# First and second expert rows of a hybrid decoder: landings counted on 24 shared semaphores instead of one per ring slot

## Chip, cores and metric

The kernel runs on one core of one Trainium2 chip. The metric is the device time in microseconds of one launch. Everything is float32.

## What is computed

Two residual layers over 272 tokens (16 meta tokens and 256 others) of width 1024: layer 0 mixes with sliding-window and latent attention, layer 1 with gated linear attention (GLA). Behind each mixer stands a retrieval step (PEER), and it is this step that the change touches:

```python
def block(xb):                                  # per token and each of 8 heads
    q = (xb @ w_query).reshape(tb, PEER_HEADS, 2, PEER_KEY_DIM // 2)
    s = jnp.einsum('thpd,pnd->thpn', q, sub_keys)
    top_s, top_i = lax.top_k(s, k)              # 16 of 128 keys in both halves
    ...                                         # best 16 of the 256 pairs -> idx, gate
    u = expert_u[idx]                           # first rows, 1024 wide
    act = jax.nn.gelu(jnp.einsum('thkd,td->thk', u, xb))
    w = (gate * act).astype(xb.dtype)
    return jnp.einsum('thk,thkd->td', w, expert_v[idx])   # second rows
```

There are 16384 experts per layer. For each (token, head) 16 of them are chosen, and for each chosen expert one row of `expert_u` (the **first row**) is multiplied with the token and one row of `expert_v` (the **second row**) is added with the weight that results.

## The kernel before

**Tiles.** The (token, head) pairs are cut into 33 tiles of 128 partitions (`TILES`; tile 0 holds the meta tokens, then 8 heads for each of 2 blocks of tokens in each of 2 layers). A tile g takes 16 first rows and 16 second rows, named (g, k) with k from 0 to 15. Each "row" is one indirect DMA that gathers one 4 KB row of the table into each of 128 partitions.

**Rings.** First rows go into `urow`, a ring of 7 slots (`U_RING`), second rows into `vrow`, a ring of 10 (`V_RING`). Before the change each slot has a semaphore of its own (`u_in`, `v_in`), to which the gather adds 16; `wait_landed` (L488) waits for 16 times the number of the slot's use.

**GpSimd (POOL)** issues all the gathers in one written order (`gather`, L595, issue at L603). For i from 2 to 32 it is: first row (i, k), then, directly behind it, second row (i-1, k-4), or (i-2, 12+k) for k under 4. Before a first row it waits until the dot product seven rows earlier has read its slot (`u_used`), before a second row until the second row ten earlier has been used (`v_mixed` or `v_added`).

**VectorE (DVE)** runs `dot(i, k)` (L1592) for k = 0 to 15: wait for the first row, multiply with the token and sum. Between the dots of a tile stand: behind dot (i, 1) `weigh(i-1)` (L1620), which makes the weights of the tile before from the gelu of its 16 dots, and `choose_keys(i+1)` (L1548 to L1560); behind dot (i, 4) `choose_experts(i+1)` (L1535 to L1584), which writes `idx`, from which POOL gathers the next tile. In tiles 16 and 24 the two choosing steps stand behind dots 9 and 11. In the tiles of the GLA mixer, pieces of the mixer stand between dots, and DVE adds three second rows of each tile itself (`add_second`, L1601), six dots behind their index.

**ScalarE (ACT)** makes the gelu (L1176) and a diagonal matrix from each weight (`diagonals`, L1187). **TensorE (PE)** multiplies the diagonal with the second row and sums in PSUM (`mix`, L882, 4 matmul instructions for a second row), and runs the mixer's projections and the scores of the next tiles between them. Every engine works strictly in the written order, so what is queued behind a waiting instruction waits as well.

Of the kernel before, what the change touches and what calls it, by code (L numbers as in the profile page):

```python
# [35 lines left out]
TOPK, N_KEYS, PH = 16, 128, 8  # L36
EXPERTS = N_KEYS * N_KEYS
U_RING, V_RING = 7, 10
# [6 lines left out]
TILES = len(GATHERED)  # L45
SHARE = (1, 5, 9)

LEAD = 4
ADD_BEHIND = LEAD + 2
GAIN_PART = 32  # L50

HEAD_GROUPS = ((0,), (1, 2, 3), (4, 5, 6, 7))

# [51 lines left out]
class Steps:  # L105
# [12 lines left out]
    def chain(self, ins):  # L118
        self.did(ins)
        self.settle()  # L120

def gain_units(n):
# [61 lines left out]
def build(nc, io):  # L186
    ctx = ExitStack()
    with ctx:
        def sb(name, shape, dt=F32):
            return ctx.enter_context(nc.sbuf_tensor(name, shape, dt))  # L190

        def sem(name):
            return ctx.enter_context(nc.semaphore(name))
# [15 lines left out]
        rows512 = sb("rows512", [48, 512])  # L209
        wgate, gain_rows = rows512[0:32, :], rows512[GAIN_PART:48, :]  # L210
        onorm = sb("onorm", [P, GV])

        def part(t, at, *shape):
            n = int(np.prod(shape))
            ap = t[:, at:at + n]
            if len(shape) == 1:
                return ap
            names = "abcd"[:len(shape)]
            return ap.rearrange(f"p ({' '.join(names)}) -> p {' '.join(names)}", **dict(zip(names, shape)))

        def const(name):
            at, w = CONST_AT[name]
            return con[:, at:at + w]
# [5 lines left out]
        def bk(n, a=0, b=512):  # L229
            return bank[:, n * 512 + a:n * 512 + b]  # L230
# [42 lines left out]
        urow = part(arena, 0, U_RING, D)  # L273
        vrow = part(arena, U_RING * D, V_RING, D)
# [14 lines left out]
        idx = sb("idx", [P, 4, TOPK], U32)  # L289
# [73 lines left out]
        silu_tanh = sem("silu_tanh")  # L363
        og_ready = sem("og_ready")
        den_ready = sem("den_ready")
        u_in = [sem(f"u_in{i}") for i in range(U_RING)]
        v_in = [sem(f"v_in{i}") for i in range(V_RING)]
        u_used = sem("u_used")
        v_mixed = sem("v_mixed")
        v_added = sem("v_added")  # L370
# [16 lines left out]
        def at_least(eng, semaphore, n):  # L387

            if not (isinstance(n, int) and n <= 0):
                eng.wait_ge(semaphore, n)  # L390
# [60 lines left out]
        def mixer_turn(i):  # L451

            for b, first in FIRST.items():
                if 0 <= i - first < len(SCALAR_AT):
                    return b, i - first
            return None, 0
# [13 lines left out]
        def wait_second_used(eng, g, k):  # L470

            if k in by_vector(g):
                eng.wait_ge(v_added, ADDED[g] + by_vector(g).index(k) + 1)
            else:
                eng.wait_ge(v_mixed, MIXED[g] + by_tensor(g).index(k) + 1)
# [4 lines left out]
        def v_slot(g, k):  # L480
            return (TOPK * g + k) % V_RING

        def wait_landed(eng, kind, g, k):

            landed, ring = ((u_in, U_RING), (v_in, V_RING))[kind]
            n = TOPK * g + k
            eng.wait_ge(landed[n % ring], 16 * (n // ring + 1))

        block = ctx.enter_context(nc.Block())

# [69 lines left out]
        @block.gpsimd  # L560
        def _(pool):
            n_root = [0]

            def root(ap_in, ap_out, w):

                n_root[0] += 1
                pool.wait_ge(norm_ms, n_root[0])
                nc.gpsimd.tensor_tensor(ap_out, ap_in, const("neghalf")[:, 0:w], ALU.pow).then_inc(norm_rs, 1)  # L568


            for t in (low[:, 0], q_all[:, 0], k_all[:, 0], q_all[:, 1:3, 0:HALF, HD:QD], k_all[:, 1:3, 0:HALF, HD:QD]):
                nc.gpsimd.memset(t, 0.0).then_inc(rows_zero, 1)
            pool.wait_ge(con_in, 16)
            root(small[:, 0:3], small[:, 3:6], 3)
            root(small[:, 6:12], small[:, 12:18], 6)

            def stage(hh, par):

                pool.wait_ge(transposed, hh + 1)
                pool.sem_inc(go["pool"], 1)  # L580
                nc.gpsimd.tensor_copy(q_stage[:, par], q_all[:, :, hh, :]).then_inc(staged, 1)  # L581
                nc.gpsimd.tensor_copy(k_stage[:, par], k_all[:, :, hh, :]).then_inc(staged, 1)

            for kind in range(2):
                pool.wait_ge(heads_ready, kind + 1)
                with pool.Fori(kind * HALF // 2, kind * HALF // 2 + HALF // 2) as j:
                    for par in range(2):
                        stage(2 * j + par, par)
            root(small[:, 0:1], small[:, 3:4], 1)


            def gather(kind, g, k):

                layer = GATHERED[g][0]
                n = TOPK * g + k  # L595
                if kind == 0:

                    at_least(pool, u_used, n - U_RING + 1)
                elif n >= V_RING:
                    wait_second_used(pool, (n - V_RING) // TOPK, (n - V_RING) % TOPK)  # L600
                table, ring, landed = ((io["peer_u"], urow, u_in), (io["peer_v"], vrow, v_in))[kind]
                slot = n % (U_RING, V_RING)[kind]
                nc.gpsimd.indirect_dma_start(  # L603
                    out=ring[:, slot, :], out_offset=None, in_=table.rearrange("l e d -> (l e) d"),
                    in_offset=bass.IndirectOffsetOnAxis(ap=idx[:, g % 4, k:k + 1], axis=0)).then_inc(landed[slot], 16)

            def chosen(g):
                pool.wait_ge(idx_ready, g + 1)

            def small_root(b):  # L610
                root(small[:, b:b + 1], small[:, 3 + b:4 + b], 1)

            chosen(0)
            for k in range(U_RING):
                gather(0, 0, k)
            small_root(1)
            for k in range(U_RING, TOPK):
                gather(0, 0, k)
            for k in range(8):
                gather(1, 0, k)  # L620
            chosen(1)
            for k in range(TOPK):
                gather(0, 1, k)
                if k < 8:
                    gather(1, 0, k + 8)
            for i in range(2, TILES + 1):
                full, turn = mixer_turn(i)
                if i < TILES:
                    chosen(i)
                for k in range(TOPK):  # L630
                    if i < TILES:
                        gather(0, i, k)
                    if k >= LEAD:
                        gather(1, i - 1, k - LEAD)
                    elif i > 2:
                        gather(1, i - 2, TOPK - LEAD + k)

                    if k == 13 and i in (2, EARLY, 26):
                        small_root({2: 2, EARLY: 0, 26: 1}[i])
                    if k == 13 and full and turn == 0 or k == 15 and full and turn == 5:  # L640
                        small_root(full)
                    if k == 11 and full and turn == 4:
                        root(gms[:, 0:4], gms[:, 4:8], 4)
            for k in range(TOPK - LEAD, TOPK):
                gather(1, TILES - 1, k)
            small_root(2)
# [4 lines left out]
        def _(pe):  # L651
# [4 lines left out]
            def begin(u):  # L656

                n = UNIT_AT[u]
                if n >= 3:
                    pe.wait_ge(emptied[n % 3], n // 3)  # L660
                return UNIT_BANKS[n % 3]

            def end(ins, u):
                ins.then_inc(filled[UNIT_AT[u] % 3], 1)
# [37 lines left out]
            def spread_gains(n):  # L702
                for i in range(2):
                    u = begin(("gain", n, i))
                    row = GAIN_PART + GAIN_ROW[n] + i
                    pick_row = ident[GAIN_PART:GAIN_PART + 10, row:row + 1].broadcast_to([10, P])
                    end(nc.tensor.matmul(bk(u), pick_row, gain_rows[0:10, :], start=True, stop=True), ("gain", n, i))
# [620 lines left out]
        def _(dve):  # L1328
# [257 lines left out]
            def dot(g, k):  # L1586

                if k == 0 and (g == 0 or GATHERED[g][2] == 0):
                    dve.wait_ge(x_ready, (g + PH - 1) // PH + 1)
                wait_landed(dve, 0, g, k)  # L1590
                rows = urow[:, u_slot(g, k), :]
                v.tensor_tensor_reduce(out=rows, in0=rows, in1=xnow, scale=1.0, scalar=0.0,  # L1592
                                       op0=ALU.mult, op1=ALU.add, accum_out=dots[:, g % 2, k:k + 1]).then_inc(u_used, 1)
                if g and k - ADD_BEHIND in by_vector(g - 1):
                    add_second(g - 1, k - ADD_BEHIND)
# [213 lines left out]
```

## Time and profile before

| | us |
|---|---|
| median of 3 runs | 1951.17 |
| lowest, highest | 1947.88, 1954.93 |
| the profiled execution | 1942.34 |
| its span, first to last instruction | 1940.5 |

The profile is that of one execution. It gives busy times of the engines, groups of equal instructions with what ended the idle time before them, a list of who waited for whom, the chain of work that ended last (followed back from the last instruction), and the instructions in order of time. Times of instructions are in us from the start of the span.

### The profile page before, as it was taken

To read this page: it belongs to the slowest core of one execution; us is meant where nothing else is said; L and a number is where in the kernel's file an instruction comes from. 1 tells how busy PE (TensorE), PEld (TensorE's weight loads), DVE (VectorE), ACT (ScalarE), POOL (GpSimd) and SP (SyncE) were. 2 spreads that over 40 slices of the span, in tenths; PEclk is the share of its full clock that TensorE was granted. 3 is DMA by queue.
4 is the path that set the end of the run, shared out by engine and by line. 5 is a ranking of instruction groups with operands and counts; after the bars stand their busy time and mean duration, and the time that the engine had idled before them with its cause. 6 is when DMAs were issued, how large, how long until landed. Compare 5 with 4: busy or idle time off the path is not lost.

```text
span 1940.5 us, 14465 instructions
## 1 busy us (share of the span) xinstructions
PE 1518.9 (78%) x4023; PEld 709.0 (37%) x4023; DVE 1105.1 (57%) x2713; ACT 362.4 (19%) x916; POOL 1064.0 (55%) x1111
## 2 busy tenths in 40 slices
PE   8999985767786875789887674888887838776677
PEld 3467635325332221334433421343333413222223
DVE  2433235666476555767586556766775657665541
ACT  1032112021132111132121111221211211111111
POOL 1111013666666667657676466677666556666663
PEclk9955597978999899889999897899998979999999
DMA  5210215999999999899999898999999789998896
GB/s 177 83 50 1 87 45 225 403 357 350 346 364 347 375 370 374 312 368 388 418 410 402 326 376 311 398 418 417 418 400 389 275 338 362 371 367 328 342 378 248
DMA packets 184126, 616.74 MB, mean 318 GB/s; under 512 B 19275, under 2 KB 20811, under 8 KB 184054
## 3 DMA queue, kind: packets, MB, share of 16 engines
q0 software_dynamic: 152064, 553.72, 73.2%
q1 hardware_dynamic: 31990, 62.17, 8.6%
q8 instruction: 32, 0.52, 0.1%
q14 instruction: 40, 0.33, 0.0%
HBM read 614.77 MB, written 1.05 MB: 317 GB/s over the span
## 4 chain that ended last, share of the span: by engine, by line
PE 34%; POOL 16%; issue 16%; DVE 15%; DMA 12%; another core or an unknown queue 8%; ACT 0%; DVEq 0%; SPq 0%; POOLq 0%
POOL arena L603 16%; PE bank L882 14%; PE bank L681 8%; DMA arena<-peer_u,idx 5%; DMA arena<-peer_v,idx 5%; DVE arena L1592 5%; PE bank L783 3%; PE bank L856 2%; PE bank L755 1%; PE bank L744 1%; DMA wring<-gla_w_in 1%; PE bank L831 1%; DVE pairs L1574 1%; DVE pairs L1577 1%
## 5 line engine op out<-in xcount | busy, mean ns | idle before, releaser
L882 PE MATMUL bank<-arena 128*128 128x512 f32 x1944 | 964.4, 635 | 333.2 <-DMA arena<-peer_v,idx 134.7
L1592 DVE CUSTOM_DVE_ANT_0 arena<-arena,bank 128x1024 f32<-128x1024 f32 x528 | 627.2, 1217 | 316.6 <-DMA arena<-peer_u,idx 223.4
L603 POOL DMA_INDIRECT arena<-peer_u,idx x528 | 516.1, 977 | 353.3 <-issue 143.9
L882 PEld LDWEIGHTS bank<-arena 128*128 128x128 f32 x1944 | 366.7, 199 | 889.4 <-issue 511.3
L603 POOL DMA_INDIRECT arena<-peer_v,idx x528 | 516.7, 979 | 272.1 <-issue 140.7
L681 PE MATMUL bank<-wring,hT 128*128 128x512 f32 (+5 forms) x604 | 264.0, 592 | 7.6 <-issue 4.3
L1187 ACT ACTIVATE arena<-con,wgt 128x128 f32<-128x128 f32 x486 | 157.8, 391 | 481.5 <-issue 166.0
L681 PEld LDWEIGHTS bank<-wring,hT 128*128 128x128 f32 (+1 forms) x604 | 109.7, 184 | 153.9 <-issue 146.1
L568 POOL TENSOR_TENSOR small<-small,con 128x1 f32<-128x1 f32 (+2 forms) x12 | 9.1, 758 | 128.1 <-DVEq L1358 79.2
L1176 ACT ACTIVATE gl<-dots 128x16 f32<-128x16 f32 x33 | 7.1, 216 | 379.3 <-issue 270.3
L581 POOL COPY arena<-gws 128x288 f32 x16 | 8.9, 554 | 118.0 <-PE bank L744 101.3
L856 PE MATMUL bank<-hT,gws 128*128 128x128 f32 x256 | 40.1, 313 | 25.3 <-issue 25.2
L1548 DVE MAX8 top<-bank 128x8 f32<-128x128 f32 x66 | 16.4, 289 | 74.0 <-PE bank L866 40.7
L783 PE MATMUL bank<-arena 128*128 (+3 forms) x192 | 54.2, 437 | 1.4 <-DVE arena L1488 1.4
L1601 DVE SCALAR_TENSOR_TENSOR h<-arena,wgt,h 128x1024 f32<-128x1024 f32 x42 | 53.9, 1283 | 0.0
L1085 ACT ACTIVATE hT<-bank 128x512 f32<-128x512 f32 (+3 forms) x38 | 18.5, 536 | 173.4 <-PE bank L670 119.4
L783 PEld LDWEIGHTS bank<-arena 128*128 128x128 f32 (+1 forms) x192 | 45.6, 317 | 11.8 <-issue 6.2
L856 PEld LDWEIGHTS bank<-hT,gws 128*128 128x128 f32 x256 | 38.1, 227 | 28.8 <-issue 27.5
L1592 DVE DVE_READ_ACCUMULATOR2_ANT dots<- 128x1 f32 x528 | 43.0, 81 | 0.0
L1176 ACT ACT_TABLE_LOAD x32 | 41.1, 1283 | 0.6
L1172 ACT ACT_TABLE_LOAD x28 | 35.9, 1283 | 0.5
L1539 DVE MAX8 best<-pairs 128x8 f32<-128x256 f32 x33 | 14.1, 428 | 36.7 <-remote 30.4
(155 smaller groups left out, 970.8 us busy)
## 6 DMA issues: line engine op xcount, KB each, us to landing
wring<-gla_w_in SPq DMA_DIRECT2D x12, 2048.0 KB
arena<-peer_u,idx POOLq DMA_INDIRECT x528
arena<-peer_v,idx POOLq DMA_INDIRECT x528
wring<-gla_w_out SPq DMA_DIRECT2D x4, 2048.0 KB
wring<-peer_w_query SPq DMA_DIRECT2D x4, 2048.0 KB
wring<-attn_w_in SPq DMA_DIRECT2D x2, 2048.0 KB
wring<-attn_w_out SPq DMA_DIRECT2D x2, 2048.0 KB
gws<-peer_w_query SPq DMA_DIRECT2D x2, 2048.0 KB, 9.9
```

The lines of the kernel that those rows point to most:

```text
L603: nc.gpsimd.indirect_dma_start(out=ring[:, slot, :], out_offset=None, in_=table.rearrange("l e d -> (l e) d"), in_offset=bass.IndirectOffs ...
L681: last = nc.tensor.matmul(bank[0:parts, b * 512:b * 512 + width], lhs(k), w(k), start=(k == 0), stop=(k == n_k - 1))
L744: last = nc.tensor.transpose(bank[0:QD, a:a + n], st[0:n, par, b, :], ident[0:n, 0:n])
L755: last = nc.tensor.matmul(bk(2, a, a + w), qT_head[0:QD, par, LIVE_AT[b]:LIVE_AT[b] + P], kT_head[0:QD, par, 0:w], start=True, stop=True)
L783: last = nc.tensor.matmul(bk(6, b * HD, b * HD + HD), probT[0:n, int(kb == 0), at * P:at * P + P], v_all[0:n, kb, hh, :], start=(kb == 0), ...
L856: last = nc.tensor.matmul(bk(u, at * P, at * P + P), w[:, k, (x % 4) * P:(x % 4) * P + P], hT[:, k, b * P:b * P + P], start=(k == 0), stop ...
L882: last = nc.tensor.matmul(yacc[:, 512 * i:512 * i + 512], wdiag[:, k, :], vrow[:, v_slot(g, k), 512 * i:512 * i + 512], start=first, stop= ...
L1172: nc.scalar.activation(gate_e[:, g % 2, :], best[:, :], ACT.Exp, bias=zs[:, 0:1], accum_out=zs[:, 1:2]).then_inc(gate_exp, 1)
L1176: nc.scalar.activation(gl[:, :], dots[:, g % 2, :], ACT.Gelu_apprx_tanh).then_inc(gelu_ready, 1)
L1187: nc.scalar.activation(wdiag[:, k, :], ident if g else const("place"), ACT.Copy, scale=wgt[:, g % 2, k:k + 1]).then_inc(diag_ready, 1)
L1592: v.tensor_tensor_reduce(out=rows, in0=rows, in1=xnow, scale=1.0, scalar=0.0, op0=ALU.mult, op1=ALU.add, accum_out=dots[:, g % 2, k:k + 1] ...
L1601: v.scalar_tensor_tensor(out=h[:, b, :], in0=vrow[:, v_slot(g, k), :], scalar=wgt[:, g % 2, k:k + 1], in1=h[:, b, :], op0=ALU.mult, op1=AL ...
```

## The change

The 17 semaphores of the slots go, 24 semaphores `landed` come. `gathers()` repeats POOL's written order as a list of groups: a group is one first row and the second row gathered directly behind it, or a single row where there is no partner (tile 0, the second half of tile 1, the end). Group n lands on semaphore n mod 24. Each row of the group adds 16 when it lands, and `wait_landed` now waits, for either row of a group, for the count that is reached when all rows of the group have landed. Order and number of the instructions are the same on each engine.

```diff
+LAND_RING = 24
...
+def gathers():
+
+    yield from ([(0, 0, k)] for k in range(TOPK))
+    yield from ([(1, 0, k)] for k in range(TOPK // 2))
+    yield from ([(0, 1, k)] + ([(1, 0, k + TOPK // 2)] if k < TOPK // 2 else []) for k in range(TOPK))
+    for i in range(2, TILES + 1):
+        for k in range(TOPK):
+            second = [(1, i - 1, k - LEAD)] if k >= LEAD else [(1, i - 2, TOPK - LEAD + k)] if i > 2 else []
+            yield ([(0, i, k)] if i < TILES else []) + second
+    yield from ([(1, TILES - 1, k)] for k in range(TOPK - LEAD, TOPK))
...
-        u_in = [sem(f"u_in{i}") for i in range(U_RING)]
-        v_in = [sem(f"v_in{i}") for i in range(V_RING)]
+        landed = [sem(f"landed{i}") for i in range(LAND_RING)]
...
+        LANDING, counts = {}, [0] * LAND_RING
+        for n, rows in enumerate(gathers()):
+            counts[n % LAND_RING] += 16 * len(rows)
+            for row in rows:
+                LANDING[row] = (n % LAND_RING, counts[n % LAND_RING])
+
         def wait_landed(eng, kind, g, k):
 
-            landed, ring = ((u_in, U_RING), (v_in, V_RING))[kind]
-            n = TOPK * g + k
-            eng.wait_ge(landed[n % ring], 16 * (n // ring + 1))
+            n, count = LANDING[kind, g, k]
+            eng.wait_ge(landed[n], count)
...
-                table, ring, landed = ((io["peer_u"], urow, u_in), (io["peer_v"], vrow, v_in))[kind]
+                table, ring = ((io["peer_u"], urow), (io["peer_v"], vrow))[kind]
                 slot = n % (U_RING, V_RING)[kind]
                 nc.gpsimd.indirect_dma_start(
                     out=ring[:, slot, :], out_offset=None, in_=table.rearrange("l e d -> (l e) d"),
-                    in_offset=bass.IndirectOffsetOnAxis(ap=idx[:, g % 4, k:k + 1], axis=0)).then_inc(landed[slot], 16)
+                    in_offset=bass.IndirectOffsetOnAxis(ap=idx[:, g % 4, k:k + 1], axis=0)).then_inc(landed[LANDING[kind, g, k][0]], 16)
```

## Rows read from the trace of the kernel before

**Rows 1.** The page: span, and busy time of the engines.
```profile
span 1940.5 us, 14465 instructions
...
PE 1518.9 (78%) x4023; PEld 709.0 (37%) x4023; DVE 1105.1 (57%) x2713; ACT 362.4 (19%) x916; POOL 1064.0 (55%) x1111
```
**Rows 2.** The page: rate in 40 slices; the gathers' queue (packets, MB, share).
```profile
GB/s 177 83 50 1 87 45 225 403 357 350 346 364 347 375 370 374 312 368 388 418 410 402 326 376 311 398 418 417 418 400 389 275 338 362 371 367 328 342 378 248
...
q0 software_dynamic: 152064, 553.72, 73.2%
```
**Rows 3.** The page's costliest groups: count, busy, mean ns, idle before and its enders.
```profile
L1592 DVE CUSTOM_DVE_ANT_0 arena<-arena,bank 128x1024 f32<-128x1024 f32 x528 | 627.2, 1217 | 316.6 <-DMA arena<-peer_u,idx 223.4
L603 POOL DMA_INDIRECT arena<-peer_u,idx x528 | 516.1, 977 | 353.3 <-issue 143.9
```
**Rows 4.** Waits: engine, line, awaited work: us in total, times, longest.
```profile
DVE arena L1592 <- DMA arena<-peer_u,idx: 223.4, 156, 5.2
...
POOL arena L603 <- DVE dots L1592: 128.9, 61, 10.1
...
POOL arena L603 <- PE bank L882: 63.5, 49, 7.6
```
**Rows 5.** Timeline, POOL and DVE around the start of tile 10 (start, us).
```profile
748.56 0.95 POOL L603 DMA_INDIRECT arena<-peer_u,idx  x1 [0.30 <-issue]
...
749.81 0.95 POOL L603 DMA_INDIRECT arena<-peer_v,idx  x1 [0.30 <-issue]
...
755.30 1.22 DVE L1592 CUSTOM_DVE_ANT_0 arena<-arena,bank 128x1024 f32<-128x1024 f32 x1 [1.27 <-DMA arena<-peer_u,idx]
...
756.45 0.23 DVE L1620 SCALAR_TENSOR_TENSOR wgt<-gate_e,z,gl 128x16 f32<-128x16 f32 x1
```
**Rows 6.** The chain that ended last: two landings of first rows (start, us, what).
```profile
346.14 5.66 DMA arena<-peer_u,idx
...
1799.53 6.07 DMA arena<-peer_u,idx
```
**Rows 7.** The same chain, inside the choosing steps of tile 10.
```profile
760.02 2.26 another core or an unknown queue
...
766.16 5.34 issue
...
772.39 4.00 another core or an unknown queue
```
**Rows 8.** Timeline of tile 10, where POOL stops and starts again.
```profile
774.92 0.95 POOL L603 DMA_INDIRECT arena<-peer_v,idx  x1 [0.30 <-issue]
...
776.42 0.43 DVE L1539 MAX8 best<-pairs 128x8 f32<-128x256 f32 x1 [4.03 <-remote]
...
784.98 0.94 POOL L603 DMA_INDIRECT arena<-peer_u,idx  x1 [9.12 <-DVE dots L1592]
```
**Rows 9.** The chain at the start of tile 17.
```profile
1111.33 5.41 DMA arena<-peer_u,idx
...
1118.24 15.79 issue
```
**Rows 10.** Timeline: first and last instruction of one `choose_experts` while POOL stands.
```profile
1102.88 0.42 DVE L1535 MAX8 best<-pairs 128x8 f32<-128x256 f32 x1
...
1108.39 0.17 DVE L1584 TENSOR_TENSOR idx<-picked 128x16 uint32<-128x16 f32 x1
```
**Rows 11.** Timeline of tile 29: a second row that waits for its slot.
```profile
1738.42 0.95 POOL L603 DMA_INDIRECT arena<-peer_u,idx  x1 [0.30 <-issue]
...
1743.90 0.94 POOL L603 DMA_INDIRECT arena<-peer_v,idx  x1 [4.54 <-PE bank L882]
...
1744.33 1.22 DVE L1592 CUSTOM_DVE_ANT_0 arena<-arena,bank 128x1024 f32<-128x1024 f32 x1 [1.22 <-DMA arena<-peer_u,idx]
```
**Rows 12.** Timeline: the last dot of the last tile.
```profile
1894.57 1.22 DVE L1592 CUSTOM_DVE_ANT_0 arena<-arena,bank 128x1024 f32<-128x1024 f32 x1 [4.96 <-DMA arena<-peer_u,idx]
```
**Rows 13.** The chain: TensorE behind it.
```profile
1899.60 17.61 PE bank L882 x41
```

## The prediction, made before the kernel was run
> **What bounds the kernel now.** I read the page first: the span is 1940.5 us and no engine fills it, VectorE is busy for 57% of it and GpSimd for 55% [rows 1]. So some loop of waits sets the time, and the question is whether it passes through the landing that the change alters. The costliest groups say what each engine does per row: a dot takes 1217 ns, and a gather takes 977 ns of GpSimd on the average [rows 3]. The timeline shows gathers that follow each other at 1.25 us when nothing stops them (748.56 and 749.81, [rows 5]). A tile of 32 gathers then needs 32 x 1.25 = 40 us of GpSimd; 33 tiles, without stops, would take 1320 us.
>
> The transfers are nearly as slow as the issues. 553.72 MB in 1056 gathers is 0.524 MB for each, and at the best rate of any slice, 418 GB/s, that is 1.25 us [rows 2]. So a second row, issued 1.25 us behind its first row, also lands about 1.25 us behind it.
>
> The list of waits shows both sides of the loop. VectorE waits for first rows 156 times, 223.4 us in total, and GpSimd waits for dots to free its slots 61 times, 128.9 us, and for TensorE 49 times, 63.5 us [rows 4]. That is: within a tile VectorE first catches up with the landings and waits for them; then it stops for the two choosing steps, the ring of seven fills, and GpSimd stands. The chain that ended last crosses from a landing of a first row to VectorE at 14 places from 346.14 to 1799.53 us, 10 of them at dot (i, 1) of a tile; those two are the first and the last [rows 6].
>
> **The change, part by part.**
>
> Semaphores: 24 in place of 17, with the same number of waits and of increments on each engine, and no instruction added, removed or moved. Cost 0; nothing has to hide it.
>
> Second rows, waited for by TensorE or by VectorE's own adds: the group is complete when the second row is, as the first was issued ahead of it and is as large. Cost 0.
>
> First rows, waited for by VectorE: here a wait is added. Dot (i, k) now also waits for the second row gathered directly behind. Behind the waiting dot are queued, on VectorE, the weights of the tile before, the choosing of the next tile's rows, and the release of the ring slot; ScalarE's diagonals and TensorE's mixing wait for the weights, GpSimd for the slot and the indices. How late the dot becomes is not in the trace of before. From below it is 0, where the second row has landed by the time VectorE comes for the first; from above it is the stop of GpSimd between the two issues: second row 1743.90, first row 1738.42, 5.48 us, while the dot ran at 1744.33 [rows 11]. Such a stop makes one dot late by some 5 us, but the next first row is issued behind that second row anyway, so the next dot comes only one step later than before. I take 1.25 us, the distance of the issues and of the landings, for a dot that starts as soon as its row is there, such as the one at 755.30, and 0 for a dot with a backlog ahead of it.
>
> A constant lateness of 1.25 us does not add up over the 16 dots of a tile: the landings come 2.5 us apart and a dot takes 1.2. It adds up only once per turn of the loop, where VectorE's lateness passes to GpSimd or TensorE. So I go through the 14 crossings of the chain.
>
> In 5 of them VectorE goes on without a stall behind the landing until something is released. In tile 17 the landing that began at 1111.33 is followed by the weights and then by 15.79 us in which ScalarE and TensorE take them up [rows 9]. There the whole 1.25 us is passed on: 5 x 1.25 = 6.3 us.
>
> In 9 of them the chain then runs into waits inside VectorE's own block that no written wait explains. In tile 10 these are 2.26, 5.34 and 4.00 us [rows 7], the last of them ends at 776.42, half a microsecond after GpSimd stopped (774.92 plus 0.95), and GpSimd goes on only 9.12 us after its stop, when dot (10, 5) is done [rows 8]. With GpSimd standing, the whole `choose_experts` takes 1102.88 to 1108.56, 5.7 us [rows 10]; in tile 10, with gathers running, the same block had begun before 766.16 [rows 7] and reaches its fourth operation only at 776.42. So small operations of VectorE are held up while gathers run and are let go when GpSimd stops. How far they got by then depends only in part on when they started: a block that begins 1.25 us later has perhaps one operation of 0.4 to 0.9 us less behind it, or none. Each crossing is bounded by 0 and 1.25; I take 0.6, the middle, since no row is nearer to either end: 9 x 0.6 = 5.4 us, bounds 0 and 11.3.
>
> The Trainium skill, "SBUF — State Buffer", section "Who interferes with whom", says that VectorE and GpSimd share a pair of ports under an exclusive lock that is held for one instruction. By that alone no stall should outlast one gather of 0.95 us, and the lateness would pass in full, 14 x 1.25 = 17.5 us; the row of 5.34 us, over four gathers, speaks against it, and the sum does not use it.
>
> The other turns of the loop, some 18 tiles of 33 where the chain stays on GpSimd, TensorE or a second row's landing: lateness counts there only once it exceeds the slack of a path off the chain. Bounds 0 and 18 x 1.25 = 22.5 us; I take 0.1 us for each, 2 us.
>
> The end: the last dot starts at 1894.57 [rows 12] and would be 1.25 us later, but TensorE then still has 17.61 us of mixing in a row from 1899.60 [rows 13], with second rows of the tile before at its front. Cost 0; if the cover were gone, 1.25.
>
> Sum: 6.3 + 5.4 + 2 = 13.7 us, from 6.3 to 6.3 + 11.3 + 22.5 = 40. On the profiled execution's 1942.34 us that is 1956; the median of before lies 8.8 us above that execution, and the forecast is for a median: 1951.2 + 13.7 = **1965 us**.
>
> **The rivals.**
>
> *Swallowed.* VectorE's waits are hidden by the stalls that only a stop of GpSimd ends, and the 5 open crossings have other paths close beside them. For it: the wait that ends right behind the stop of GpSimd [rows 8]. Against it: tile 17 [rows 9], where weights, not slots, are waited for. It gives 0 to 6 us more, 1951 to 1957, or with the scatter of the runs 1946 to 1957.
>
> *The coupling feeds itself.* A dot now waits for a second row whose slot TensorE frees, TensorE waits for the weights, and these for a dot: every tile takes the full 1.25 us, and stops such as [rows 11] reach the weights. It gives 1951 + 33 x 1.25 = 1992, up to 2000. Against it: only the one dot in front of the stop is late by some 5 us; the slot that it frees is wanted seven first rows later.
>
> *Faster.* The held-up operations of VectorE are let go by short stops of GpSimd. Later dots free slots later, so GpSimd meets a full ring a little earlier, inside `choose_keys` or `choose_experts` rather than behind them. One stop of under 1 us there could save a wait such as 5.34 us [rows 7]. It decides for the gain if it happens in more than about 3 tiles (3 x 5 = 15 us against the loss of 13.7), and in 6 tiles gives 1951 + 14 - 30 = 1935. Against it: GpSimd stops at first row (10, 12) already, and lateness of 1.25 us moves only whether VectorE is ready.
>
> *The change does not do what it says.* Were the second rows landed whenever VectorE comes, nothing changes. The dot at 755.30 started before a row issued at 749.81 could land, as the landing issued at 748.56 took until shortly before it [rows 5]; so this is only the lower bound of the terms.
>
> **How the numbers follow.** Forecast's case (1957 to 1985): 0.60. Swallowed (1946 to 1957): 0.24. Self-feeding (above 1985): 0.08. Faster (below 1946): 0.08. The range leaves out both outer cases: 1946 to 1985. About 0.3%, 6 us, is what a measurement can tell from no change. It reaches from 1945.3 to 1957, which is the swallowed case: within 0.3% 0.24, faster 0.08, slower 0.60 + 0.08 = 0.68.
>
> **What would show it right or wrong.** VectorE's waits before dots are now ended by second rows, and their total rises above 223.4 us; dots that start with the landing stand 1.25 us later against the issue of their first row. The weights of tile 10 stand 1.25 us further behind the issue of first row (10, 1) than 756.45 - 748.56 = 7.89 us. GpSimd's waits for dots rise above 128.9 us by about the loss of the span. If VectorE's stalls of the kind of 5.34 us change by more than 10 us in total, in either direction, the terms of this sum are not what decided.

## The result: 0.55% slower, and the profile after

| | before | changed |
|---|---|---|
| median of 42 runs, us | 1952.16 | 1963.48 |
| lowest to highest, us | 1933.26 to 1971.17 | 1940.39 to 1984.01 |
| span of the profiled execution, us | 1940.5 | 1956.9 |

The ratio is 1.0055, with a 95% interval of 1.0033 to 1.0077: 6 to 15 us more. Forecast were 13.7 us; the medians differ by 11.3. Single executions scatter far more than that, so one pair of profiles shows mechanisms and not the size of the difference. The ratios here and below leave out executions that are over 1.5% slower than the fastest of their kernel, so they differ a little from the ratios of the medians.

The page of the changed kernel: span and busy times, then the groups of the dots and of the gathers of first rows, which answer to [rows 1] and [rows 3].

```profile
span 1956.9 us, 14465 instructions
...
PE 1532.8 (78%) x4023; PEld 710.7 (36%) x4023; DVE 1105.5 (56%) x2713; ACT 360.4 (18%) x916; POOL 1058.6 (54%) x1111
...
L1611 DVE CUSTOM_DVE_ANT_0 arena<-arena,bank 128x1024 f32<-128x1024 f32 x528 | 628.2, 1217 | 338.3 <-DMA arena<-peer_v,idx 222.6
L622 POOL DMA_INDIRECT arena<-peer_u,idx x528 | 516.2, 978 | 380.9 <-DVE dots L1611 172.1
```

The number of instructions and the cost of each dot and gather are the same. What moved is the idle time before them: 316.6 to 338.3 us before the dots, 353.3 to 380.9 us before the gathers of first rows. The list of waits says by whom (it answers to [rows 4]):

```profile
DVE arena L1611 <- DMA arena<-peer_v,idx: 222.6, 143, 6.9
POOL arena L622 <- DVE dots L1611: 172.4, 72, 10.1
...
DVE arena L1611 <- DMA arena<-peer_u,idx: 5.4, 8, 0.8
```

VectorE's waits before dots are now ended by second rows (`peer_v`), which no dot waited for before; 5.4 us are left for first rows.

The timeline at the start of tile 10, as in [rows 5]:

```profile
764.46 0.95 POOL L622 DMA_INDIRECT arena<-peer_u,idx  x1 [0.30 <-issue]
...
765.71 0.95 POOL L622 DMA_INDIRECT arena<-peer_v,idx  x1 [0.30 <-issue]
...
772.09 1.22 DVE L1611 CUSTOM_DVE_ANT_0 arena<-arena,bank 128x1024 f32<-128x1024 f32 x1 [1.27 <-DMA arena<-peer_v,idx]
...
773.24 0.23 DVE L1639 SCALAR_TENSOR_TENSOR wgt<-gate_e,z,gl 128x16 f32<-128x16 f32 x1
```

Dot (10, 1) starts 772.09 - 764.46 = 7.63 us behind the issue of its first row, against 755.30 - 748.56 = 6.74 before; the weights follow at 8.78 us, against 7.89. That is 0.9 us in this tile. Over tiles 2 to 31 the distance from the issue to dot 1 has a median of 8.11 us, against 6.58. Compared tile by tile, the difference has a median of 1.2 us, and the 30 differences add up to 27 us.

Yet tile 10 itself is only 1.0 us longer. Before dot (10, 5) its choosing step is held up, as in [rows 8]:

```profile
789.79 0.09 DVE L1555 MATCH_VALUE_LOAD pairs<-best,pairs 128x8 f32 x1 [5.29 <-remote]
...
794.71 0.43 DVE L1558 MAX8 best<-pairs 128x8 f32<-128x256 f32 x1 [4.03 <-remote]
...
801.53 0.95 POOL L622 DMA_INDIRECT arena<-peer_u,idx  x1 [9.80 <-DVE dots L1611]
```

From its first operation to the dot behind it, `choose_experts` takes 15.9 us here and took 17.7 us before; the tile, from dot (10, 1) to dot (11, 1), takes 52.6 against 51.6 us. In tiles 18 and 26, held up in both profiles, the length is the same (53.1 and 53.0, 53.4 and 53.5 us). In tiles 6 to 9 the step is held up longer than before. Tile 7 is the clearest. Before, it ran free, although gathers went on beside it:

```profile
626.79 0.42 DVE L1535 MAX8 best<-pairs 128x8 f32<-128x256 f32 x1
...
629.07 0.95 POOL L603 DMA_INDIRECT arena<-peer_v,idx  x1 [0.30 <-issue]
...
632.53 1.21 DVE L1592 CUSTOM_DVE_ANT_0 arena<-arena,bank 128x1024 f32<-128x1024 f32 x1
```

and changed, with GpSimd's last gather before its stop between the two:

```profile
635.51 0.42 DVE L1554 MAX8 best<-pairs 128x8 f32<-128x256 f32 x1
...
642.35 0.96 POOL L622 DMA_INDIRECT arena<-peer_v,idx  x1 [0.30 <-issue]
...
651.56 1.21 DVE L1611 CUSTOM_DVE_ANT_0 arena<-arena,bank 128x1024 f32<-128x1024 f32 x1
```

5.7 us against 16.0. Tiles 6 to 9 together are 13 us longer than before. This is no rule, though: in tile 13 the step grew from 5.9 to 13.0 us and the tile became 1.6 us shorter, while tiles 19, 22 and 24 became 2 to 3 us longer with a step of the same length. From tile 5 to tile 10 the changed profile falls behind by 15 us (dot (5, 1) is 1.4 us later than before, dot (10, 1) 16.8 us), and from there on it stays 12 to 19 us behind: the last dot is 13.4 us later. That could be the change or the scatter, which is what the runs had to settle.

### The profile page after: what moved, and what is told of

It reads as the page before. It is cut to its first block, busy times and chain, and to the rows that moved or that the text cites. A ratio compares the mean times of both kernels' runs of the same rounds, so it can differ in the third digit from the quotient of the medians.

```text
span 1956.9 us, 14465 instructions
## 1 busy us (share of the span) xinstructions
PE 1532.8 (78%) x4023; PEld 710.7 (36%) x4023; DVE 1105.5 (56%) x2713; ACT 360.4 (18%) x916; POOL 1058.6 (54%) x1111
## 4 chain that ended last, share of the span: by engine, by line
PE 32%; DVE 20%; issue 16%; DMA 12%; POOL 12%; another core or an unknown queue 7%; ACT 0%; DVEq 0%; SPq 0%; POOLq 0%
PE bank L901 13%; POOL arena L622 12%; DMA arena<-peer_v,idx 10%; PE bank L700 8%; DVE arena L1611 7%; PE bank L802 3%; PE bank L875 2%; PE bank L774 1%; PE bank L763 1%; DMA arena<-peer_u,idx 1%; DVE pairs L1596 1%; DMA wring<-gla_w_in 1%; DVE pairs L1593 1%; DVE picked L1597 1%
## 5 line engine op out<-in xcount | busy, mean ns | idle before, releaser
L901 PE MATMUL bank<-arena 128*128 128x512 f32 x1944 | 983.4, 645 | 340.8 <-DMA arena<-peer_v,idx 140.1
L1611 DVE CUSTOM_DVE_ANT_0 arena<-arena,bank 128x1024 f32<-128x1024 f32 x528 | 628.2, 1217 | 338.3 <-DMA arena<-peer_v,idx 222.6
L622 POOL DMA_INDIRECT arena<-peer_u,idx x528 | 516.2, 978 | 380.9 <-DVE dots L1611 172.1
L901 PEld LDWEIGHTS bank<-arena 128*128 128x128 f32 x1944 | 372.6, 203 | 906.6 <-issue 513.7
```

Source lines behind the costliest of these rows:

```text
L622: nc.gpsimd.indirect_dma_start(out=ring[:, slot, :], out_offset=None, in_=table.rearrange("l e d -> (l e) d"), in_offset=bass.IndirectOffs ...
L901: last = nc.tensor.matmul(yacc[:, 512 * i:512 * i + 512], wdiag[:, k, :], vrow[:, v_slot(g, k), 512 * i:512 * i + 512], start=first, stop= ...
```

## The experiments

All ratios are to the kernel before, measured with the kernel in question and on the same chip. There were three groups of four kernels, two of them on one chip and the third on another. The kernel before had medians of 1933.26 us in the first (own24, wait_only, wait_first2, wait_rest), 1942.98 us in the second (wait_late, wait_double, pause_before, pause_after) and 1931.6 us in the third (wait_ahead, pair_first2, pair_rest, pause11).

**Semaphores alone.** The changed kernel, every row a group of its own:

```diff
-        for n, rows in enumerate(gathers()):
+        for n, rows in enumerate([row] for rows in gathers() for row in rows):
```

> The 24 semaphores of the change, but each row is a group of its own, so a dot waits for its first row alone. My theory (the added wait for the second row costs the time, the semaphores nothing): as the kernel before, ratio 1.000 within 0.4%. Rival (the number or order of the semaphores costs): 1.005 or more, as the changed kernel.

Measured: 1935.83 us, 1.0001 (0.9958 to 1.0044). The 24 semaphores cost nothing that can be seen. The interval's upper end, 0.44%, lies below 0.55%, so the semaphores alone are not the cause; that they have a smaller part in it is not excluded.

**The wait alone.** The kernel before with its slot semaphores, and a second wait ahead of each dot (`behind(g, k)` is the second row that the change pairs with it):

```diff
                 wait_landed(dve, 0, g, k)
+                if behind(g, k):
+                    wait_landed(dve, 1, *behind(g, k))
```

> The kernel before with its 17 slot semaphores, and each dot also waits for the second row gathered directly behind its first row. My theory: as the changed kernel, ratio 1.004 to 1.008 (8 to 16 us), with GpSimd's waits for dots above 128.9 us. Rival (semaphores): 1.000.

Measured: 1947.15 us, 1.0081 (1.0037 to 1.0126). The loss is there without the 24 semaphores. Its list of waits has the mark of the changed kernel: second rows end 212.4 us of VectorE's waits before dots.

This form has a defect, though. The second wait is an instruction of its own: 14926 instead of 14465 instructions.

**Which dots.** The same added wait for dots 0 and 1 only (`if k < 2 and behind(g, k)`), and for the rest (`if k >= 2 and behind(g, k)`):

> The kernel before, where only dots 0 and 1 of each tile also wait for the second row behind. My theory, by which the lateness passes to the weights and the choosing steps behind dot 1: most of the loss, ratio 1.003 to 1.007. Rival (the lateness of later dots frees ring slots late and costs): 1.000 to 1.002.

Measured: 1951.05 us, 1.0077 (1.0030 to 1.0125), with 14523 instructions, only 58 more than before.

> The kernel before, where only dots 2 to 15 of each tile also wait for the second row behind, the complement of the run before. My theory: little, ratio 0.999 to 1.003, as these dots have a backlog or are followed by none of the loop's steps. Rival (later dots, ring slots): 1.004 to 1.008.

Measured: 1949.87 us, 1.0105 (1.0046 to 1.0164). My theory gave this run 0.999 to 1.003, and it missed: the later dots cost something too, or the 403 added instructions do. A narrower cut, `if k >= 5 and g not in (16, 24) and behind(g, k)`:

> The kernel before, where only dots 5 to 15 also wait for the second row behind, and none in tiles 16 and 24, whose choosing steps stand behind dots 9 and 11. If the loss of the run wait_rest came from dots 2 to 4 (ahead of choose_experts) and from these two tiles: ratio 0.998 to 1.003. If late release of ring slots costs: 1.005 to 1.010, as wait_rest.

Measured: 1953.82 us, 1.0071 (1.0032 to 1.0109). Again a miss, now with 320 added instructions.

**The control for the added instructions.** Each dot from (2, 5) on also waits for the second row gathered directly *ahead* of its first row:

```diff
+        def ahead(g, k):
+            if g < 2 or (g == 2 and k < 5):
+                return None
+            j = k - 1 - LEAD
+            return (g - 1, j) if j >= 0 else (g - 2, TOPK + j)
...
+                if ahead(g, k):
+                    wait_landed(dve, 1, *ahead(g, k))
                 wait_landed(dve, 0, g, k)
```

> Control for the added instructions: the kernel before, where each dot from tile 2 on also waits for the second row gathered directly ahead of its first row, which should have landed already. As many added waits as wait_only, no lateness. If added wait instructions cost nothing: 0.997 to 1.003. If they account for wait_rest and wait_late: 1.004 to 1.010.

Measured: 1940.48 us, 1.0044 (1.0008 to 1.0079), with 14919 instructions. The 454 added waits cost some 9 us by themselves (2 to 15 by the interval), which comes to 0.02 us for each. Where these arise is not shown: dots that follow each other without a pause start 1.14 us apart, with the added waits as without. wait_only, wait_rest and wait_late contain this cost and can't be used for the split between dots. wait_first2 can: at this rate its 58 added instructions make about 1 us of its 0.77%. For wait_only it means that the loss of the wait is not resolved from that of its instructions. That the wait costs rests on kernels with equally many instructions: own24 (1.0001) against the changed kernel (1.0055), and against the next run.

**The split without added instructions.** The changed kernel, where groups with k < 2 stay pairs and all other rows become groups of their own, and its complement:

```diff
+        def split(groups):
+            for rows in groups:
+                kind, g, k = rows[0]
+                if len(rows) == 1 or k < 2:
+                    yield rows
+                else:
+                    yield from ([row] for row in rows)
+
-        for n, rows in enumerate(gathers()):
+        for n, rows in enumerate(split(gathers())):
```

> The changed kernel, where a first row shares its semaphore count with the second row behind it only for k = 0 and 1; all other rows are groups of their own. Unlike wait_first2 this adds no instruction. My theory (dot 1, with the weights and choosing steps behind it, carries the loss): ratio 1.003 to 1.007. Rival (the loss sits at the other dots): 1.000 to 1.002.

Measured: 1949.47 us, 1.0087 (1.0055 to 1.0119). Late dots 0 and 1, one in eight of the dots, bring a loss that is no smaller than that of all, as far as the intervals tell. wait_first2, in another form and on another chip, gave nearly the same.

> The complement: the changed kernel, where only the groups with k = 2 to 15 are shared and the rows of k = 0 and 1 are groups of their own; no instruction added. My theory: 0.998 to 1.003, and the 1.0105 of wait_rest came from its 403 added instructions. Rival (later dots cost as much): 1.005 and more.

Measured: 1946.42 us, 1.0057 (1.0020 to 1.0094). Dots 2 to 15 alone cost as well against the kernel before, while dot 1 is on time (its distance from the issue has a median of 6.54 us); the theory that only dot 1 carries the loss is wrong, by this run. Against own24, whose interval reaches 1.0044, it is not quite resolved; wait_rest (1.0105, of which its added instructions make some 0.4%) points the same way. The two halves together, 1.4% (1.0 to 1.9% by their intervals), are more than the whole, 0.55% with an upper end of 0.77%. The whole was measured in runs of its own and not beside the halves; with this reservation, the cost is not a sum over dots.

**How it grows.** The changed kernel, where dots 0 to 14 from tile 2 on also wait for the next group:

```diff
                 wait_landed(dve, 0, g, k)
+                if 2 <= g and k < TOPK - 1:
+                    wait_landed(dve, 0, g, k + 1)
```

> The changed kernel, where dots 0 to 14 of the tiles from 2 on also wait for the next group, so they start about 2.5 us later again, 3.75 us behind their own landing. If lateness passes in proportion: three times the loss, ratio 1.015 to 1.02 to the kernel before. If it only decides in which tiles VectorE's block is held up by the gathers (swallowed in the others): little more than the changed kernel, 1.005 to 1.010. A third: the ring of 7 gets too short and it costs 1.04 and more.

Measured: 1963.98 us, 1.0113 (1.0077 to 1.0149), with 14892 instructions. The 427 added ones would make some 8 us of it at the rate of wait_ahead. VectorE's waits before dots rise a great deal:

```profile
DVE arena L1613 <- DMA arena<-peer_v,idx: 305.5, 176, 6.7
```

They were 223.4 us before and 222.6 us in the changed kernel. Of the 82 us more than before some 21 us (1963.98 - 1942.98; 15 to 29 us by the interval) arrive at the end. Over tiles 2 to 31 the distance from issue to dot 1 has a median of 10.83 us. Tile by tile, dot 1 is 3.8 us later than before, three times as much as in the changed kernel, and the 30 differences add up to 119 us; about four fifths of it vanish. Without the share of the added instructions some 13 us are left, hardly more than the 11.3 us of the change. The proportional outcome (1.015 to 1.020) is just excluded by the interval and more clearly so without that share, and the third outcome, a ring of 7 that is too short (1.04), is excluded.

**With GpSimd stopped during the choosing step.** GpSimd waits for the next tile's indices ahead of first row (i, 8), except in tiles 16 and 24:

```diff
                 for k in range(TOPK):
+                    if k == 8 and i + 1 < TILES and not (full and turn == 6):
+                        chosen(i + 1)
                     if i < TILES:
                         gather(0, i, k)
```

> The kernel before, where GpSimd waits ahead of first row (i, 8) until the indices of tile i+1 are ready (not in tiles 16 and 24), so that no gather runs beside most of choose_experts. Theory that the hold-up of VectorE by running gathers costs more than the stop: choose_experts falls to about 6 us in nearly all tiles, the wait for dots nearly vanishes, ratio 0.98 to 0.995. Rival (the stop only moves, the ring is drained while GpSimd stands): 1.00 to 1.02.

Measured: 2031.98 us, 1.0472 (1.0425 to 1.0519).

> The same stop of GpSimd in the changed kernel. With no hold-up left to swallow it, the lateness of 1.25 us at dot 1 should pass into the indices and so to GpSimd in each tile: ratio to the run pause_before of 1.010 to 1.020 (20 to 40 us), more than the 1.0055 without the stop. Rival (what the change costs does not depend on the hold-up): 1.003 to 1.008 over pause_before.

Measured: 2045.15 us, 1.0542 (1.0497 to 1.0587). The slowest run of the first (2036.86) is faster than the fastest of the second (2040.65), so this pair, whose runs scatter little, is the clearest view of the change: 2045.15 - 2031.98 = 13.2 us, 0.65%. Not the 20 to 40 us that I expected with nothing left to swallow the lateness. Tile 10 in both shows why. First without the pairing, GpSimd's last gather before its stop and VectorE's block:

```profile
792.01 0.95 POOL L603 DMA_INDIRECT arena<-peer_v,idx  x1 [0.30 <-issue]
...
794.77 0.42 DVE L1537 MAX8 best<-pairs 128x8 f32<-128x256 f32 x1
797.66 0.09 DVE L1538 MATCH_VALUE_LOAD pairs<-best,pairs 128x8 f32 x1 [2.47 <-remote]
...
803.17 0.95 POOL L603 DMA_INDIRECT arena<-peer_u,idx  x1 [10.20 <-DVE idx L1586]
```

then with it:

```profile
791.07 0.95 POOL L622 DMA_INDIRECT arena<-peer_v,idx  x1 [0.30 <-issue]
...
795.97 0.42 DVE L1556 MAX8 best<-pairs 128x8 f32<-128x256 f32 x1
796.79 0.09 DVE L1557 MATCH_VALUE_LOAD pairs<-best,pairs 128x8 f32 x1 [0.40 <-DVE best L1556]
...
802.29 0.95 POOL L622 DMA_INDIRECT arena<-peer_u,idx  x1 [10.27 <-DVE idx L1605]
```

The block starts 1.81 us behind the end of the last gather (792.96) without the pairing and 3.95 us (792.02) with it, 2.1 us later. But its second operation starts at 4.70 and 4.77 us, and GpSimd stands for 10.20 and 10.27 us. The lateness came out of the hold-up of 2.47 us, of which 0.40 is left. Over tiles 2 to 31 the times from the end of dot 4 to the start of dot 5 add up to 195.2 us without and 172.6 us with the pairing: 23 us of lateness are swallowed there. Dot 1 is later by 1.4 us in the median of the tile-by-tile differences, 41 us in 30 tiles; 23 swallowed and 13 measured leave some 5 us for other slack. These sums are of one execution of each.

GpSimd's stop, meant as a gain (0.98 to 0.995), cost 89 us: its waits for dots nearly vanish (24.9 us), but GpSimd then waits for indices (351.8 us, 79.0 before) and VectorE for landings (372.4 us, 223.4 before), since the ring runs empty.

**A version that might beat both**, the same stop with 11 in place of 8:

> A candidate to beat both: the kernel before, where GpSimd waits for the indices of tile i+1 ahead of first row (i, 11), one pair ahead of the place where it stops for dot 5 anyway (not in tiles 16 and 24). In a tile where VectorE is held up, GpSimd then stops 2.5 us earlier and goes on with the indices rather than with dot 5, 1.3 us sooner after its stop: 14 such tiles, ratio 0.985 to 0.995. Rival (as with the stop at row 8, the run of the ring is worth more): 1.003 or more.

Measured: 1940.33 us, 1.0041 (0.9995 to 1.0087). No gain. GpSimd's waits for dots fell from 128.9 to 39.9 us and were waits for indices instead (223.4 us, 79.0 before). I had expected 0.985 to 0.995. No run found a version faster than the kernel before.

## Why the prediction was right, point by point

**Semaphores cost 0**: held, 1.0001 in own24, up to 0.44% by the interval.

**The added wait makes a landing-bound dot 1.25 us late**: held. Dot 1 of tile 10 is 0.9 us late, and the tile-by-tile differences have a median of 1.2 us.

**Lateness adds up once per turn of the loop, through dot 1**: half right. Dots 0 and 1 alone suffice (1.0087 in pair_first2), but dots 2 to 15 alone, with dot 1 on time, cost 1.0057. The prediction priced these at nothing, apart from the few crossings of its chain, and argued that the landings come slowly enough for each delay to die out by the next dot. By pair_rest, the one clean run that there is, that is the step that failed. Which release of a slot, mixer piece or choosing step carries the loss of the later dots was not found: the narrower cut, wait_late, had the added instructions in it and says nothing clean.

**Part of the lateness is swallowed by hold-ups that GpSimd's stop ends**: that a part is swallowed held in pause_before against pause_after, 23 of 41 us. The price of 0.6 of 1.25 us per such crossing, half passed on and half swallowed, came near this share (23 / 41 = 0.56). How the hold-ups work was read too simply, in two ways. First, they do not end when GpSimd stops. Behind the operation at 776.42 in [rows 8], the kernel before had two more in tile 10, of 0.97 us before 777.82 and of 1.60 us before 779.92, which is 4.05 us behind the end of the last gather (775.87):

```profile
779.92 0.18 DVE L1568 CAST top_f<-top_i 128x32 f32<-128x32 uint32 x1 [1.60 <-remote]
```

Second, gathers that run beside the block do not always hold it up: in 10 of its 33 uses, tile 7 among them, it took under 6 us in the kernel before with 3 or 4 gathers issued during it.

**The sum**: 13.7 us forecast, 11.3 us between the medians, 6 to 15 us by the interval. The total is right, but its terms (6.3, 5.4 and 2) are not confirmed one by one, and no row stood behind the 0.1 us per turn of the third. They left out nearly all of dots 2 to 15, and since halves of the change seem to add up to more than the whole, a sum over the crossings of one chain is not how this kernel answers. That it came within 3 us is partly luck.

**The rivals.** Swallowed (0 to 6 us): just excluded by the lower end, 1.0033 or 6.4 us. Self-feeding (41 us, 1.021): excluded by the upper end, 1.0077, and even three times the lateness (wait_double) gave only 1.0113. Faster: excluded.

**The signs that I named.** Waits ended by second rows: right. Total of waits before dots above 223.4 us: 228.0, right but weak. GpSimd's waits for dots rising with the loss: 128.9 to 172.4 us, but they are 163.5 us in own24, which is not slower, so this sign tells nothing. The weights of tile 10: 0.89 us further behind, not 1.25. The last one, hold-ups changing by more than 10 us as a proof against the sum, came out just so: over tiles 1 to 31 `choose_experts` takes 308 us before and 319 us in the changed kernel. But it was badly chosen: own24, which is not slower, has 337 us. The number of tiles in which the step takes 14 us or more varies as well (8 before, 10 in own24 and in the changed kernel, 14 in pair_first2), without an order that follows the time.

## What to carry to other kernels

Sharing a completion count between two transfers makes the first reader wait for the second transfer: here about 1.2 us for a dot that follows its landing closely, and nothing that could be seen for the semaphores. In this loop of coupled queues such a delay did not pass through in full, and testing it by parts can mislead: each half alone cost about as much as both. To isolate a wait, change what an existing wait counts rather than add a wait instruction, since 454 added ones cost 2 to 15 us here.

## What was unexpected in the hardware

VectorE's held-up operations are not let go when GpSimd's last gather ends in the record. In the two stopped kernels above, the second operation of the block started 4.70 and 4.77 us behind the end of that gather, although the operation ahead of it had ended 2.5 us earlier in one and 0.4 us earlier in the other. Over the 29 blocks of these two kernels that were held up behind the stop, the last wait ended 2.4 to 5.0 us behind the last gather, with a median of 4.5 us. Gathers recorded at 0.95 us are thus followed by hold-ups that last much longer. Yet in 10 of 33 blocks of the kernel before, gathers ran beside the block and held it up by 0.3 us at most. What GpSimd or the queue still does in that time, and what decides whether VectorE is held up, the trace does not show, and no run here tried it.
